# The end of a hybrid decoder layer: last chunk half unsplit, ln2 in three loads, the last norm shared with TensorE and ScalarE

### What does this kernel compute?

```
x = LN(ALPHA*x + mix @ w_out + b_out) * ln1_g + ln1_b          # attention | conv module in mix
h = causal_dwconv3(x @ ffn_w_up)                               # 2 x 5504 columns, halves u and g
f = silu(h_g) * h_u
x = LN(ALPHA*x + f @ ffn_w_down) * ln2_g + ln2_b               # f: 5504 rows of w_down, 2048 columns out
```

### Which lines change?

Five edits at the end of the program:

- `product` of group 20 comes at +4 instead of +5, ahead of the low halves of chunk 40.
- Of chunk 42 only pieces 0 and 1 are split. Banks 2 and 3 take one plain float32 matmul each (`act_f` stationary, the loaded chunk moving).
- ln2 is loaded as a row of 1024 shifts on one partition (4 KB), the gain broadcast over 70 rows (560 KB) and the first 1024 shifts broadcast (280 KB). VectorE waits for the gain only behind the statistics, and for the shifts ahead of `shifted`.
- The norm: VectorE scales banks 2 and 3 in one instruction, takes 1/std, makes `diag`, a 70 x 70 diagonal matrix of 1/std, scales banks 0 and 1 in one instruction and shifts them. TensorE adds in psum, for banks 2 and 3, ones x shift row and diag x scaled rows; in between it runs 4 matmuls of the constant `mean_c`. ScalarE copies the two banks out. -mean/std is no longer made.
- GpSimd's two multiplications go; it sets `ones` much earlier. The stores go in the order 2, 0, 3, 1.

```diff
+BY_DVE = 2
+SPLIT_LAST = 2
...
+        diag = work[0:OWN, 0:OWN]
+        ones = rstd[0:1, 0:OWN]
...
+        ln2_row = ring[0:1, slot(len(STREAM)), 0:D_MODEL - BY_DVE * BANK]
+        ln2_g, ln2_b = ring[0:OWN, slot(len(STREAM) + 1), :], ring[0:OWN, slot(len(STREAM) + 2), 0:BY_DVE * BANK]
...
+        def split_pieces(n):
+
+            return pieces(n)[:SPLIT_LAST] if n == len(STREAM) - 1 else pieces(n)
...
-            for i, cols in enumerate(pieces(n)):
+            for i, cols in enumerate(split_pieces(n)):
...
-            for i in range(2):
-                slot_free(len(STREAM) + i)
-                sp.dma_start(ln2[i], dram["ln2"][:, i, :]).then_inc(ln2_loaded, 16)
-            for b in range(N_BANKS):
-                sp.wait_ge(*((y_ready, b + 1) if b < N_BANKS - 1 else (y_last_ready, 1)))
+            slot_free(len(STREAM))
+            sp.dma_start(ln2_row, dram["ln2_row"]).then_inc(ln2_row_loaded, 16)
+            slot_free(len(STREAM) + 1)
+            sp.dma_start(ln2_g, dram["ln2_g"]).then_inc(ln2_g_loaded, 16)
+            slot_free(len(STREAM) + 2)
+            sp.dma_start(ln2_b, dram["ln2_b"]).then_inc(ln2_b_loaded, 16)
+            for b, (made, count) in ((2, (y_copied, 1)), (0, (y_ready, 1)), (3, (y_copied, 2)), (1, (y_ready, 2))):
+                sp.wait_ge(made, count)
...
+                    if piece >= len(split_pieces(n)):
+                        pe.wait_ge(*loaded(n, piece))
+                        mm = pe.matmul(rows_bank(b), act_f[:, 0, :], ring[:, slot(n), b * BANK:(b + 1) * BANK], start=False, stop=True,
+                                       skip_group_check=True)
+                        if b < N_BANKS - 1:
+                            mm.then_inc(bank_done, 1)
+                        continue
...
+            pe.wait_ge(h_ready, len(GROUPS))
+            pe.wait_ge(ones_set, 1)
+            pe.wait_ge(ln2_row_loaded, 16)
+            for b in range(BY_DVE, N_BANKS):
+                pe.matmul(psum[0:OWN, b, :], ones, ln2_row[:, (b - BY_DVE) * BANK:(b - BY_DVE + 1) * BANK], start=True, stop=False)
+            keep_clock(IDLE_END, 0)
+            pe.wait_ge(y_scaled, 1)
+            pe.wait_ge(diag_ready, 1)
+            for b in range(BY_DVE, N_BANKS):
+                pe.matmul(psum[0:OWN, b, :], diag, tok_rows[:, b * BANK:(b + 1) * BANK], start=False, stop=True).then_inc(y_shifted, 1)
...
-            act.wait_ge(row_scale, 2)
-            act.activation(tok_rows[:, D_MODEL - BANK:], rows_bank(N_BANKS - 1), ACT.Identity, scale=row_stats[:, 3:4],
-                           bias=row_stats[:, 4:5]).then_inc(rows_normed[0], 1)
+            for b in range(BY_DVE, N_BANKS):
+                act.wait_ge(y_shifted, b - BY_DVE + 1)
+                act.activation(tok_rows[:, b * BANK:(b + 1) * BANK], psum[0:OWN, b, :], ACT.Copy).then_inc(y_copied, 1)
...
-                    if now == last + (5 if g < len(GROUPS) - 1 else 4):
+                    if now == last + (5 if g < len(GROUPS) - 2 else 4):
                         product(g)
...
+            def scaled(first, end):
+                cols = slice(first * BANK, end * BANK)
+                rows = psum[0:OWN, ROWS + first:ROWS + end, :].rearrange("p b c -> p (b c)")
+                dve.scalar_tensor_tensor(out=tok_rows[:, cols], in0=rows, scalar=row_stats[:, 0:1], in1=ln2_g[:, cols],
                                          op0=ALU.subtract, op1=ALU.mult).then_inc(y_scaled, 1)
...
-            dve.wait_ge(ln2_loaded, 16 * 2)
             variance(2, len(STREAM) - 1)
             dve.wait_ge(row_var, 2)
-            scaled(0)
-            scaled(1)
-            row_scales(2)
-            shifted(0)
-            scaled(2)
-            shifted(1)
-            shifted(2)
+            dve.wait_ge(ln2_g_loaded, 16)
+            scaled(BY_DVE, N_BANKS)
+            dve.wait_ge(row_std, 2)
+            step(dve.reciprocal(row_stats[:, 3:4], row_stats[:, 2:3]))
+            dve.tensor_scalar(diag, ident[0:OWN, 0:OWN], row_stats[:, 3:4], None, ALU.mult).then_inc(diag_ready, 1)
+            scaled(0, BY_DVE)
+            dve.wait_ge(y_scaled, 2)
+            dve.wait_ge(ln2_b_loaded, 16)
+            for b in range(BY_DVE):
+                shifted(b)
...
+                    pool.memset(ones, 1.0).then_inc(ones_set, 1)
...
-            last = slice(D_MODEL - BANK, D_MODEL)
-            pool.wait_ge(ln2_loaded, 16 * 2)
-            pool.wait_ge(rows_normed[0], N_BANKS // 2 + 1)
-            pool.tensor_tensor(tok_rows[:, last], tok_rows[:, last], ln2[0][:, last], ALU.mult).then_inc(y_last_scaled, 1)
-            pool.wait_ge(y_last_scaled, 1)
-            pool.tensor_tensor(tok_rows[:, last], tok_rows[:, last], ln2[1][:, last], ALU.add).then_inc(y_last_ready, 1)
```

More of the change, by code:

```diff
@@ L79 @@
 LOWS = 2
-IDLE_FIRST, IDLE_NORM = 8, 10
+IDLE_FIRST, IDLE_NORM, IDLE_END = 8, 10, 4
 X1_TILES = 2
@@ L125 @@
 _INS = dict(x=(P, KT, XW), w=(N_RAW, P, CHUNK), w_out=(KT, P, CHUNK), w_up=(2 * FT, P, CHUNK), w_down=(FT, P, CHUNK),
-            ln2=(OWN, 2, D_MODEL), params=(P, N_PARAMS),
+            ln2_g=(OWN, D_MODEL), ln2_b=(OWN, BY_DVE * BANK), ln2_row=(1, D_MODEL - BY_DVE * BANK), params=(P, N_PARAMS),
             mask=(OWN, KEYS), k_hist=(P, WINDOW), v_hist=(WINDOW, P), conv_hist=(P, CT, TAPS - 1),
@@ L245, in build_program @@
         first_loaded = [sem(f"first_loaded{i}") for i in range(X_PARTS)]
-        ln2_loaded = sem("ln2_loaded")
+        ln2_row_loaded, ln2_g_loaded, ln2_b_loaded, ones_set = (sem(n) for n in ("ln2_row_loaded", "ln2_g_loaded", "ln2_b_loaded", "ones_set"))
         par_loaded, att_loaded, conv_loaded, ffn_loaded = (sem(n) for n in ("par_loaded", "att_loaded", "conv_loaded", "ffn_loaded"))
@@ L267, in build_program @@
             sem(n) for n in ("up_out", "up_turn", "h_hist", "h_ready", "h_saved", "tap0", "tap1", "tap2", "silu_done", "act_made", "act_hi_made", "act_ready"))
-        y_scaled, y_ready, y_last_scaled, y_last_ready = (sem(n) for n in ("y_scaled", "y_ready", "y_last_scaled", "y_last_ready"))
+        y_scaled, y_ready, diag_ready, y_shifted, y_copied = (sem(n) for n in ("y_scaled", "y_ready", "diag_ready", "y_shifted", "y_copied"))
         dve_step = sem("dve_step")
@@ L308, in loaded @@
             return w_loaded[s], 16 * (raw + n // SLOTS + 1)
-        ln2 = [ring[0:OWN, slot(len(STREAM) + i), :] for i in range(2)]
+        ln2_row = ring[0:1, slot(len(STREAM)), 0:D_MODEL - BY_DVE * BANK]
+        ln2_g, ln2_b = ring[0:OWN, slot(len(STREAM) + 1), :], ring[0:OWN, slot(len(STREAM) + 2), 0:BY_DVE * BANK]
         def x1_tiles(p):
@@ L495, in for_glu, with keep_clock @@
                 return x[:, k, XW - GLU_W:]
-            def keep_clock(count):
+            def keep_clock(count, bank=STAT):
                 for _ in range(count):
-                    pe.matmul(psum[:, STAT, 0:P], mean_c[:, :], mean_c[:, :], start=True, stop=True)
+                    pe.matmul(psum[:, bank, 0:P], mean_c[:, :], mean_c[:, :], start=True, stop=True)
             pe.wait_ge(consts_set, 2)
@@ L976, in _ @@
                         other_taps(g)
-                    if now == last + (5 if g < len(GROUPS) - 1 else 4):
+                    if now == last + (5 if g < len(GROUPS) - 2 else 4):
                         product(g)
                 low(n)
-            def scaled(b):
-                cols = slice(b * BANK, (b + 1) * BANK)
-                dve.scalar_tensor_tensor(out=tok_rows[:, cols], in0=rows_bank(b), scalar=row_stats[:, 0:1], in1=ln2[0][:, cols],
+            def scaled(first, end):
+                cols = slice(first * BANK, end * BANK)
+                rows = psum[0:OWN, ROWS + first:ROWS + end, :].rearrange("p b c -> p (b c)")
+                dve.scalar_tensor_tensor(out=tok_rows[:, cols], in0=rows, scalar=row_stats[:, 0:1], in1=ln2_g[:, cols],
                                          op0=ALU.subtract, op1=ALU.mult).then_inc(y_scaled, 1)
@@ L986, in shifted @@
                 cols = slice(b * BANK, (b + 1) * BANK)
-                dve.wait_ge(y_scaled, b + 1)
-                dve.scalar_tensor_tensor(out=tok_rows[:, cols], in0=tok_rows[:, cols], scalar=row_stats[:, 3:4], in1=ln2[1][:, cols],
+                dve.scalar_tensor_tensor(out=tok_rows[:, cols], in0=tok_rows[:, cols], scalar=row_stats[:, 3:4], in1=ln2_b[:, cols],
                                          op0=ALU.mult, op1=ALU.add).then_inc(y_ready, 1)
-            dve.wait_ge(ln2_loaded, 16 * 2)
             variance(2, len(STREAM) - 1)
             dve.wait_ge(row_var, 2)
-            scaled(0)
-            scaled(1)
-            row_scales(2)
-            shifted(0)
-            scaled(2)
-            shifted(1)
-            shifted(2)
+            dve.wait_ge(ln2_g_loaded, 16)
[8 more added lines that the diff above has]
+                shifted(b)
         @block.gpsimd
@@ L1111, in layouts @@
     shared = dict(w=w, w_out=out, w_up=up, w_down=ffn_w_down[0].reshape(FT, P, CHUNK),
```

(3 more changed lines are left out.)

### What did one profiled run look like?

One profiled execution on the slowest core, in us unless ns is written; L12 is line 12 of the kernel. 1 busy time (PEld: TensorE's weight loads), 2 busy tenths in 40 slices (PEclk: granted clock), 3 DMA queues, 4 the chain that ended last, 5 costly groups with the idle time before them and its releaser, 6 DMA issues.

```text
span 577.8 us, 9377 instructions; the slowest of 8 cores (574.0 to 577.8 us)
## 1 busy us (share of the span) xinstructions
PE 543.5 (94%) x2948; PEld 372.3 (64%) x2948; DVE 470.9 (81%) x567; ACT 379.5 (66%) x465; POOL 120.8 (21%) x117
## 2 busy tenths in 40 slices
PE   6799999996999799999999999999999999999982
PEld 6788899993556466666666666666666666655741
DVE  0034448899988788999999999999999999988996
ACT  0135540313695679787788878778887878877780
POOL 0300036685000304211111101111110113121121
PEclk9999999998899799999999999999999999999997
DMA  8999999999999999999999999999999999999971
GB/s 207 323 296 325 339 339 324 341 341 324 324 340 336 347 295 346 334 345 348 339 326 339 336 348 338 343 340 331 337 344 340 342 339 334 337 340 337 323 185 48
DMA packets 28860, 185.16 MB, mean 320 GB/s; under 512 B 3234, under 2 KB 4328, under 8 KB 7424
## 3 DMA queue, kind: packets, MB, share of 16 engines
q1 hardware_dynamic: 28092, 183.52, 95.5%
q10 hardware_dynamic: 720, 1.04, 0.5%
HBM read 182.94 MB, written 1.62 MB: 319 GB/s over the span
## 4 chain that ended last, share of the span: by engine, by line
PE 69%; SPq 10%; DMA 9%; DVE 5%; issue 4%; ACT 1%; DVEq 1%; POOL 0%; ACTq 0%; POOLq 0%
PE psum L430 17%; PE psum L434 17%; PE psum L431 17%; PE psum L418 12%; SPq L395 8%; DMA sb_ring<-w_down 6%; DMA sb_ring<-w 3%; DVE sb_work L841 2%; DVE sb_w_lo L349 1%; PE psum L469 1%; PE psum L487 1%; DVE sb_bank_stats L881 1%; PE psum L478 1%; PE psum L574 1%; PE psum L449 1%
## 5 line engine op out<-in xcount | busy, mean ns | idle before, releaser
L349 DVE TENSOR_TENSOR sb_w_lo<-sb_ring,sb_w_hi 128x2048 fp32r<-128x2048 f32 (+2 forms) x153 | 337.1, 2218 | 26.6 <-PE psum L434 15.3
L343 ACT ACTIVATE sb_w_hi<-sb_ring 128x2048 fp32r<-128x2048 f32 (+2 forms) x153 | 275.8, 1819 | 56.4 <-PE psum L434 43.3
L430 PE MATMUL psum<-sb_w_hi,sb_mix_hi 128*70 128x512 f32 (+1 forms) x412 | 162.5, 396 | 1.3 <-DVE sb_mix_lo L871 0.8
L431 PE MATMUL psum<-sb_w_hi,sb_mix_lo 128*70 128x512 f32 (+1 forms) x412 | 161.1, 393 | 0.0
L434 PE MATMUL psum<-sb_w_lo,sb_mix_hi 128*70 128x512 f32 (+1 forms) x412 | 111.6, 394 | 3.7 <-DVE sb_w_lo L349 3.6
L418 PE MATMUL psum<-sb_ring 128*128 128x100 f32 (+2 forms) x832 | 101.6, 283 | 6.5 <-DMA sb_ring<-w 6.5
L418 PEld LDWEIGHTS psum<-sb_ring 128*128 128x128 f32 x832 | 98.8, 193 | 11.8 <-issue 11.8
L434 PEld LDWEIGHTS psum<-sb_w_lo,sb_mix_hi 128*70 128x70 f32 x412 | 57.3, 141 | 42.7 <-issue 8.3
L430 PEld LDWEIGHTS psum<-sb_w_hi,sb_mix_hi 128*70 128x70 f32 x412 | 58.3, 141 | 39.2 <-issue 4.3
L431 PEld LDWEIGHTS psum<-sb_w_hi,sb_mix_lo 128*70 128x70 f32 x412 | 58.3, 141 | 36.1 <-issue 1.3
L1031 POOL COPY sb_work<-sb_f_hist 128x8 f32<-128x8 f32 (+1 forms) x22 | 42.7, 1942 | 129.7 <-DVE sb_work L914 72.6
(11 more groups left out here) (109 smaller groups left out, 309.8 us busy)
## 6 DMA issues: line engine op xcount, KB each, us to landing
sb_ring<-w_up SPq DMA_DIRECT2D x86, 1024.0 KB, 20.8
sb_ring<-w_down SPq DMA_DIRECT2D x39, 1024.0 KB, 23.3
sb_ring<-w SPq DMA_DIRECT2D x25, 1024.0 KB, 28.1
sb_ring<-w_out SPq DMA_DIRECT2D x16, 1024.0 KB, 14.3
sb_ring<-w_down SPq DMA_DIRECT2D x4, 512.0 KB, 26.5
sb_ring<-w_down SPq DMA_DIRECT2D x8, 256.0 KB, 19.9
sb_ring<-x SPq DMA_DIRECT2D x4, 396.0 KB, 6.5
sb_ring<-ln SPq DMA_DIRECT2D x2, 560.0 KB
```

The lines of the kernel that those rows point to most:

```text
L343: act.activation(w_hi[:, n % SPLITS, cols], ring[:, slot(n), cols], ACT.Copy).then_inc(hi_made, 1)
L349: dve.tensor_tensor(w_lo[:, n % LOWS, cols], ring[:, slot(n), cols], w_hi[:, n % SPLITS, cols].bitcast(F32), ALU.subtract).then_inc(lo_mad ...
L430: pe.matmul(out, hi, w, start=start, stop=False, skip_group_check=True)
L431: pe.matmul(out, lo, w, start=False, stop=False, skip_group_check=True)
```

### How long did it take before?

| | |
|---|---|
| three runs | 579.43, 579.25, 579.05 us, median 579.25 |
| profiled execution | 579.36 us |
| its spans, cores 0 to 7 | 577.0, 575.9, 577.8, 574.8, 576.9, 574.0, 574.5, 576.9 us |
| core 2 (slowest): busy PE, DVE, ACT, POOL | 94%, 81%, 66%, 21% of 577.8 us |
| HBM traffic of core 2 | 319 GB/s over the span, queue of SP 95.5% of 16 engines |

### Did it help?

New time over old: 0.9929, so faster.

The changed kernel takes 575.58 us (median of six runs, 574.14 to 577.31) against 579.34 for the kernel before (six runs, 578.99 to 580.49): ratio 0.9929, 95% interval 0.9911 to 0.9947. That is 3.76 us less; 576.0 was forecast. The profiled execution after is the longest of its six, 577.31 us, 1.61 of it outside the span of its slowest core.

The account below looks back on a forecast made before the run. VectorE's order stalls TensorE 2.10 us before chunk 40; then an ln2 wait and a serial norm bound core 2's end. 577.8 - 1.76 (aggregate) - 1.65 (tail) + 0.2, plus 1.56 outside the span, less 0.11: 576.0 us; range 575.2 to 577.6.

Parts of the forecast that it names:

- The stall, and what is late next: Ahead of chunk 40: moving group 20's product removes TensorE's 2.10 us delay; chunk 40's low halves are late next.
- Half unsplit: Chunk 42, banks 2 and 3: float32 matmuls at 0.87 us each cost TensorE 0.36, free VectorE 1.2 earlier for statistics.
- Rival E: Float32 matmuls of chunk 42 and the norm: passes take 0.23 us, giving 574.9 us; chance 0.04.
- ln2: Loads before the last norm: statistics no longer wait; the one-row load, in by 565.4 at the latest, costs nothing.
- F: Norm on TensorE: the one-row load lands late and makes the kernel slower, 581.2 us if at 571; chance 0.03.
- B: Chunk 42: late loads set the end, so only the tail's 1.65 us remains, 577.6 us (576.9 to 578.4); chance 0.13.
- Aggregate: -1.76: Last norm on core 2: the statistics' aggregate starts at 566.25 instead of 568.01, 1.76 us earlier.
- The tail: -1.65: After the aggregate on core 2: time to the last store's issue falls from 7.1 to 5.45 us, 1.65 less.
- The sum 22.5: Whole end stretch: 22.5 us from VectorE's first low half of chunk 39 to the end of the span.
- a sign of being wrong: Final stores: a store pair ending more than 2.9 us after the last issue would show the prediction wrong.
- C: Before the diagonal matmuls: TensorE's clock falls, so the two take 1.74 us longer, giving 577.7 us; chance 0.06.
- A: Whole kernel end: the forecast itself holds, 575.3 to 576.9 us; chance 0.70.

Follow-up runs that it names:

- Run 1: Changed kernel with group 20's product back at +5: chunk 42 out at 14.68 to 14.70, aggregate at 15.58 to 15.60 us on seven cores.
- run 2: Changed kernel with all four pieces of chunk 42 split again: aggregate at 14.52 us instead of 14.10; median 592.26 us, ratio 0.9979.
- run 3: Changed kernel with VectorE waiting for ln2 ahead of the statistics again: aggregate at 14.1 us on four cores, 14.90 to 16.58 on the others.
- run 4: Changed kernel with two unused GpSimd multiplications beside VectorE's shifts: two shifts 3.46 us instead of 1.41, last store issued 7.35 behind the aggregate.
- run 9: Changed kernel without its four clock-keeping matmuls: diagonal passes slow on four of eight cores, 1.33 us of idle on a fallen and an unfallen core.
- run 6: Changed kernel with six float32r passes over 512 columns for the four clock-keeping matmuls: diagonal passes 1.88 us on all cores, end 22.35 to 22.83.
- run 12: Changed kernel with six float32r clock-keeping passes and bank 3's store issued by ScalarE: last issue 5.32 to 5.41 us behind the aggregate, end 22.6 to 23.0.
- run 7: Changed kernel with three banks shifted by VectorE and one diagonal matmul: that matmul 1.05 us, last store 5.96 to 5.98 us behind the aggregate.

### Why the prediction came out as it did, by its own steps

**The stall, and what is late next.** As argued. act_lo ends at 3.31, as forecast, and TensorE's next wait is that for the low halves of chunk 40, at 4.60 from the origin on core 2 (forecast 4.63). Run 1 shows it by taking the move back: 1.48 us.

**Half unsplit.** The float32 matmul, whose price no row showed, was taken at 0.87: two end 0.86 apart by the statistics that wait for them, inside the bounds 0.46 to 1.78. Rival E falls. Chunk 42 is out 0.05 earlier than forecast; "alone the edit costs TensorE 0.36" measured 0.33 (run 2) and 0.30 (run 1 against before).

**ln2.** Nothing waits for the three loads any more, neither VectorE nor TensorE; F didn't occur. B's effect occurs in small: on core 6 ScalarE waits 0.79 us for a piece of chunk 42, which is out 0.3 late.

**Aggregate: -1.76** for core 2. Forecast at 14.15, measured 14.09 to 14.20 on seven cores. The gain of a core depends on how late its ln2 was: 1.2 on cores 1 and 7 of before, 4.3 on core 3.

**The tail: -1.65.** On core 2 the second copy ends 4.89 behind the aggregate (forecast 4.95), the last store starts at 5.4 (5.45). From there to the end 2.6 to 3.4 us passed on the eight cores, forecast 2.9. Cores 2 (3.4) and 4 (3.0) lie above the 2.9 that the prediction named as a sign of being wrong. Their last packet moved as early as that of the other cores with the same clock; behind it 1.2 and 1.1 us passed instead of 0.6 to 0.7, and why is open. The sum 22.5 from origin to end was 22.45 to 22.89 on five cores. The fit that the prediction quotes from "DMA: Bandwidth & Descriptors", Anatomy of one DMA, in the Trainium skill is stated there for transfers issued by GpSimd; these four are issued by SP and overlap, and the sum doesn't use it.

**The step that missed is C.** The prediction gave a fall of the clock 0.06, "the kept matmuls leave only 0.7 us of idle", so it took idle time for the cause and its shortness for safety. Its own rows spoke against that reading: core 0 lost its clock behind 1.97 us of idle time, but core 2 sat idle 1.93 and its passes stayed at 0.40. The kept matmuls left even less, 0.24, and the clock fell on three of eight cores, among them the one that set the profiled time. Its price was right: 1.74 was forecast for the diagonal passes and 3.65 - 1.91 = 1.74 measured, and that execution took 577.31, C's time of 577.7 within 0.4. The chance of 0.06 was too low.

**How much of the fit is luck.** The median lies 0.4 below A, but not by the path of the sum. Core 2, on which the sum was made, was forecast to end at 574.6 and ended at 572.2, because its origin came 2.75 us earlier than before (549.35 against 552.10), in a stretch that the change leaves as it was but for GpSimd's memset. Over the cores the origins lie from 546.7 to 552.1 before and from 547.6 to 552.0 after. The time belongs to the core on which a late origin and, as on core 0, a fallen clock meet; that this came near A's number is partly chance. What bears A out are the stages on the five cores that kept their clock. That the wide spread of the six runs, 3.2 us against 1.5 before, comes from which cores fall is argued, not shown: one of those executions has a trace.

**What lets it fall** is narrowed down, not settled. With two diagonal matmuls and either the float32 clock-keeping matmuls or none, the diagonal passes were slow on 24 of 56 profiled cores (the changed kernel twice, runs 1 to 4, 9); with dense float32r passes on 0 of 16 (runs 6 and 12), with one diagonal matmul on 0 of 16, although that leaves 0.57 us of idle time. The 56 don't say that idle time is nothing: with the gap of 0.24 us 11 of 36 cores were slow, with 0.43 to 2.74 us 13 of 20.

And the two zeros say less than they seem to. In all 14 traces the moments at which the granted clock of a core falls to 0.50 or comes back from there to 1.00 lie on a regular grid, to 0.01 us, and where this grid lies differs from core to core. Of the 36 cores with the gap of 0.24 us, all 11 whose grid has a point between 2.0 and 3.1 us behind the aggregate lost their clock at it, and none of the 25 others lost it before the diagonal passes were over. Nine of these 25 have a point between 1.2 and 2.0, where two cores of run 9 fell without the kept matmuls. So which core falls is a matter of what TensorE does ahead of certain moments, and in this kernel of chance. Of the 16 cores with dense passes only two have a point between 2.0 and 3.1 (cores 3 and 4 of run 12, at 2.73 and 3.09); both kept their clock (rows of core 3 above). Of the 16 with one diagonal matmul one has (core 3 of run 7, at 3.04), when that matmul was already done. That dense passes hold the clock thus rests on two cores, one of them at the edge of the stretch, and that one diagonal matmul is safe isn't shown. Which of the kind, the number or the idle time of the float32 matmuls decides wasn't separated either: run 6 changes kind and gap together, run 7 shortens the stretch. "TensorE: Matmul & The Clock Gate", Part 1, in the Trainium skill calls the throttled level the default, which activity lifts. The runs agree in that falls came earlier, at 1.2 us instead of 2.0 or later, where run 9 took matmuls away.

### What carries over to other kernels?

When a serial tail is handed to TensorE, price it at both of its clocks and ask what it did just before, not only how long it paused: small float32 matmuls that fill the records did not hold the clock on 11 of 36 cores here. Before a count of cores is taken for proof that a remedy works, look whether those cores were in danger at all. Take edits of one stage together: unsplitting a chunk cost 0.3 us while TensorE was the late one and gained 0.4 once VectorE was. Issuing the last store 0.45 us earlier gained nothing here, since the movement of the four stores set the end.

### What did the runs show of the hardware that was not expected?

- TensorE's granted clock fell from 1.00 to 0.50 while its records show 1.76 us or more busy in every 2 us (core 0 after).
- The falls of a core's clock to 0.50 lie on a grid of the core's own; the same program loses its clock on the cores whose grid has a point in the 2.0 to 3.1 us behind the aggregate (11 of 11), and on no other before its diagonal passes are over (0 of 25).
- A float32 matmul over 512 columns costs the same from one partition as from 128: four records took 1.93 us (L620) and 1.88 us (L462).
- A 70 x 512 shift on VectorE takes 0.74 to 0.75 us alone (core 2 after) and 1.74 to 1.79 beside a GpSimd multiplication (core 2 of run 4).
